# Contracting two of four modulation pieces off TensorE, and reordering the casts before the recurrence

### Which function is being tuned?

```python
mod = jax.nn.silu(c) @ w_ada[l] + b_ada[l]
shift, scale, gate = jnp.split(mod, 3, axis=-1)
h = rms_norm(x, g_pre[l]) * (1.0 + scale[:, None, :]) + shift[:, None, :]
proj = h @ w_in[l]
hq, hf, hi, hg, dq, dk, dv, dg, ma, mb = jnp.split(proj, split_idx, axis=-1)
...
log_f, k_in = ...  # from hf and lb_logits
o_a = hgrn2_chunked(hq, k_in, hi, log_f)  # then rms_norm, * silu(hg)
o_b = diff_attention(dq, dk, dv, lam)  # then rms_norm, * silu(dg)
y = jax.nn.sigmoid(ma) * (o_a @ w_branch_a[l]) + jax.nn.sigmoid(mb) * (o_b @ w_branch_b[l])
x = x + gate[:, None, :] * rms_norm(y @ w_out[l], g_post[l])
```

### Which lines change?

Pieces 2 and 3 are no longer contracted by TensorE. ScalarE multiplies tiles 0 to 4 of each by their elements of `silu(c)`, in place; VectorE multiplies and accumulates tiles 5 to 7; GpSimd adds the five products and VectorE's partial sum into `acc`. `mod_columns` then contracts over the partitions with a column of ones, as before. VectorE also takes one more transposed block from ScalarE. The casts of M6 and M7 go from VectorE to ScalarE, and the M7 subtraction moves ahead of M4's. In the last stage some semaphores are merged, with the same waits.

```diff
+LOAD_GROUP = [4, 4, 2, 4]
+PRODUCTS_ACT = 5
+PRODUCTS_DVE = KT - PRODUCTS_ACT
...
-        XT_ON_DVE = (4, 5, 6, 7)
+        XT_ON_DVE = (4, 5, 6, 7, 11)
...
+            def mod_sum(p):
+                for kk in range(1, PRODUCTS_ACT):
+                    pool.wait_ge(s_mpa, PRODUCTS_ACT * (p - 2) + kk + 1)
...
+                    pool.tensor_tensor(ada[p][0][:, :], ada[p][0][:, :], ada[p][kk][:, :], ALU.add).then_inc(s_mpg, 1)
...
+                pool.wait_ge(s_mpd, PRODUCTS_DVE * (p - 1))
+                pool.tensor_tensor(part(acc, p), ada[p][0][:, :], ada[p][PRODUCTS_ACT][:, :], ALU.add).then_inc(s_accp, 1)
...
             for v in range(8):
                 kh, j = divmod(v, 4)
+                if v == 4:
+                    mod_sum(2)
+                    mod_sum(3)
...
-            mod_rows(2, 0)
-            mod_rows(2, 1)
             for kk in (2, 3):
                 pe.wait_ge(s_bl, blocks_done(0, 0, kk))
                 for j in range(4):
                     first_product(j, 0, 0, kk)
-                    if kk == 2 and j == 1:
-                        mod_columns(2)
                 if kk == 2:
-                    mod_rows(3, 0)
-                    mod_rows(3, 1)
-            mod_columns(3)
+                    mod_columns(2)
...
                 last.then_inc(s_proj, 1)
+                if j == 0:
+                    mod_columns(3)
...
+            def mod_product(p, kk):
...
+                act.activation(ada[p][kk][:, :], ada[p][kk][:, :], ACT.Copy, scale=c_silu[:, kk:kk + 1]).then_inc(s_mpa, 1)
...
+            mod_product(2, 0)
+            mod_product(2, 1)
             x_out(10)
-            x_out(11)
...
                 x_out(n)
+            mod_product(2, 2)
+            mod_product(2, 3)
             block_high(2)
+            mod_product(2, 4)
             block_high(3)
             block_high(6)
+            mod_product(3, 0)
             block_high(7)
-            mod_out(2)
+            for kk in range(1, PRODUCTS_ACT):
+                mod_product(3, kk)
...
-            mod_out(3)
             act.wait_ge(s_mod, 4)
             blocks(12, 16)
+            act.wait_ge(s_t2, 4)
+            act.activation(b_hi[M6][:, :], b_raw[M6][:, :], ACT.Copy).then_inc(s_bhi[M6], 1)
...
             forget_scale(0, 0)
+            act.wait_ge(s_t3, 1)
+            act.activation(b_hi[M7][:, :], b_raw[M7][:, :], ACT.Copy).then_inc(s_bhi[M7], 1)
             first_out(1, 0)
             forget(0, 1)
...
+            def mod_partial(p, kk):
...
+                if first:
+                    dve.tensor_scalar(mine[:, :], mine[:, :], c_silu[:, kk:kk + 1], None, ALU.mult).then_inc(s_mpd, 1)
+                else:
...
+                    dve.scalar_tensor_tensor(out=mine[:, :], in0=ada[p][kk][:, :], scalar=c_silu[:, kk:kk + 1], in1=mine[:, :],
+                                             op0=ALU.mult, op1=ALU.add).then_inc(s_mpd, 1)
...
+            x_out(11)
             block_low(4)
             block_low(5)
+            mod_partial(2, 5)
+            mod_partial(2, 6)
             mod_piece(1)
             affine(2)
             affine(3)
+            mod_partial(2, 7)
...
             block_low(7)
+            for kk in range(PRODUCTS_ACT, KT):
+                mod_partial(3, kk)
...
-            dve.wait_ge(s_t2, 4)
-            dve.tensor_tensor(b_raw[M4][:, :], xq[1][0][:, :], b_raw[M6][:, :], ALU.subtract).then_inc(s_t4, 1)
-            dve.tensor_copy(b_hi[M6][:, :], b_raw[M6][:, :]).then_inc(s_bhi[M6], 1)
-            dve.wait_ge(s_t4, 1)
...
-            sum_low(M6, b_raw[M6])
+            dve.wait_ge(s_t2, 4)
             sum_low(M5, b_raw[M5])
             dve.wait_ge(s_proj, 4)
             dve.tensor_tensor(b_raw[M7][:, :], xq[1][1][:, :], xq[0][1][:, :], ALU.subtract).then_inc(s_t3, 1)
-            dve.wait_ge(s_t3, 1)
-            dve.tensor_copy(b_hi[M7][:, :], b_raw[M7][:, :]).then_inc(s_bhi[M7], 1)
+            dve.tensor_tensor(b_raw[M4][:, :], xq[1][0][:, :], b_raw[M6][:, :], ALU.subtract).then_inc(s_t4, 1)
+            dve.wait_ge(s_t4, 1)
+            sum_low(M6, b_raw[M6])
             sum_low(M7, b_raw[M7])
```

More of the change, by code:

```diff
@@ L349, in build @@
         s_xl = [sem(f"s_xl{n}") for n in range(NT)]
-        s_ada = [[sem(f"s_ada{p}_{g}") for g in range(KT // GROUP)] for p in range(len(PIECES))]
+        s_ada = [[sem(f"s_ada{p}_{g}") for g in range(KT // LOAD_GROUP[p])] for p in range(len(PIECES))]
+        s_mpa, s_mpd, s_mpg, s_accp = sem("s_mpa"), sem("s_mpd"), sem("s_mpg"), sem("s_accp")
         s_const = sem("s_const")
@@ L366, in build @@
         s_lb = sem("s_lb")
-        s_gain = sem("s_gain")
         s_dv = sem("s_dv")
@@ L419, in build @@
         s_y2s = sem("s_y2s")
-        s_ro = sem("s_ro")
-        s_rsqo = sem("s_rsqo")
         s_xr = [sem(f"s_xr{n}") for n in range(4)]
@@ L539, in load_mod @@
                     sp_.dma_start(ada[p][kk][:, :].rearrange("p (z f) -> p z f", z=2),
-                                  w_mod[kk * P:(kk + 1) * P, :, a * P:b * P]).then_inc(s_ada[p][kk // GROUP], 16)
+                                  w_mod[kk * P:(kk + 1) * P, :, a * P:b * P]).then_inc(s_ada[p][kk // LOAD_GROUP[p]], 16)
             load_x(0)
@@ L723, in weights @@
                     split(v, g, {M5: a11, M7: a21, M3: a12, M4: a22}[m])
+            partial = [0]
+            def mod_sum(p):
+                for kk in range(1, PRODUCTS_ACT):
+                    pool.wait_ge(s_mpa, PRODUCTS_ACT * (p - 2) + kk + 1)
+                    if partial[0]:
+                        pool.wait_ge(s_mpg, partial[0])
+                    pool.tensor_tensor(ada[p][0][:, :], ada[p][0][:, :], ada[p][kk][:, :], ALU.add).then_inc(s_mpg, 1)
+                    partial[0] += 1
+                pool.wait_ge(s_mpg, partial[0])
+                pool.wait_ge(s_mpd, PRODUCTS_DVE * (p - 1))
+                pool.tensor_tensor(part(acc, p), ada[p][0][:, :], ada[p][PRODUCTS_ACT][:, :], ALU.add).then_inc(s_accp, 1)
             for v in range(8):
                 kh, j = divmod(v, 4)
+                if v == 4:
+                    mod_sum(2)
+                    mod_sum(3)
                 ring_free(v)
@@ L921, in mod_columns @@
                 a, b = PIECES[p]
-                pe.wait_ge(s_acc, p + 1)
+                if p < 2:
+                    pe.wait_ge(s_acc, p + 1)
+                else:
+                    pe.wait_ge(s_accp, p - 1)
+                    pe.wait_ge(s_mod, p)
                 for z in range(2):
@@ L1135, in mod_out @@
                 act.activation(part(acc, p), mod_bank, ACT.Copy, scale=1.0 / 32).then_inc(s_acc, 1)
+            def mod_product(p, kk):
+                act.wait_ge(s_silu, 1)
+                act.wait_ge(s_ada[p][kk // LOAD_GROUP[p]], 16 * LOAD_GROUP[p])
+                act.activation(ada[p][kk][:, :], ada[p][kk][:, :], ACT.Copy, scale=c_silu[:, kk:kk + 1]).then_inc(s_mpa, 1)
             HI_OF = ((M1, M7), (M2, M3))
@@ L1525, in root_o @@
             def root_o(i):
-                act.wait_ge(s_ro, i + 1)
-                act.activation(r_o[:, i:i + 1], r_o[:, i:i + 1], ACT.Sqrt, scale=RS_HALF * RS_HALF).then_inc(s_rsqo, 1)
+                act.wait_ge(s_rx, i + 3)
+                act.activation(r_o[:, i:i + 1], r_o[:, i:i + 1], ACT.Sqrt, scale=RS_HALF * RS_HALF).then_inc(s_rsq, 1)
             y_high(STEPS + M2)
@@ L1591, in _ @@
             dve.tensor_scalar(gain_a, gain_a, RS_HALF, None, ALU.mult)
-            dve.tensor_scalar(gain_b, gain_b, (1.0 - LAM_INIT) * RS_HALF, None, ALU.mult).then_inc(s_gain, 1)
+            dve.tensor_scalar(gain_b, gain_b, (1.0 - LAM_INIT) * RS_HALF, None, ALU.mult).then_inc(s_lb, 1)
             def norm(half):
@@ L1629, in mod_piece @@
                 dve.wait_ge(s_mod, p + 1)
+            def mod_partial(p, kk):
+                dve.wait_ge(s_silu, 1)
+                dve.wait_ge(s_ada[p][kk // LOAD_GROUP[p]], 16 * LOAD_GROUP[p])
+                mine, first = ada[p][PRODUCTS_ACT], kk == PRODUCTS_ACT
+                if first:
+                    dve.tensor_scalar(mine[:, :], mine[:, :], c_silu[:, kk:kk + 1], None, ALU.mult).then_inc(s_mpd, 1)
+                else:
+                    dve.wait_ge(s_mpd, PRODUCTS_DVE * (p - 2) + kk - PRODUCTS_ACT)
+                    dve.scalar_tensor_tensor(out=mine[:, :], in0=ada[p][kk][:, :], scalar=c_silu[:, kk:kk + 1], in1=mine[:, :],
+                                             op0=ALU.mult, op1=ALU.add).then_inc(s_mpd, 1)
             LO_OF = ((M1, M7), (M2, M3))
@@ L1708, in _ @@
             dve.tensor_tensor(b_raw[M7][:, :], xq[1][1][:, :], xq[0][1][:, :], ALU.subtract).then_inc(s_t3, 1)
-            dve.wait_ge(s_t3, 1)
-            dve.tensor_copy(b_hi[M7][:, :], b_raw[M7][:, :]).then_inc(s_bhi[M7], 1)
+            dve.tensor_tensor(b_raw[M4][:, :], xq[1][0][:, :], b_raw[M6][:, :], ALU.subtract).then_inc(s_t4, 1)
+            dve.wait_ge(s_t4, 1)
+            sum_low(M6, b_raw[M6])
             sum_low(M7, b_raw[M7])
-            dve.wait_ge(s_gain, 1)
```

(9 more changed lines are left out.)

### What does the profiler show before the change?

How to read it: one execution, slowest core, us unless ns; L and a number is a source line. 1 busy time by engine, 2 the same in 40 slices (tenths; PEclk the granted TensorE clock), 3 DMA queues, 4 the chain that set the end, 5 groups by cost and what they waited for, 6 DMA issues and landing times. The chain is left out here.

```text
span 880.6 us, 13227 instructions
## 1 busy us (share of the span) xinstructions
PE 849.5 (96%) x4850; PEld 664.2 (75%) x4850; DVE 596.6 (68%) x713; ACT 457.1 (52%) x842; POOL 478.8 (54%) x363
## 2 busy tenths in 40 slices
PE   5997999999999999999999999999999999999997
PEld 3676887777777777876777777778788888887885
DVE  3759762788694998785896857996401265697665
ACT  4564323785444776435955437754455641333442
POOL 7034565355564545564455654666778712236884
PEclk9999999999999999999999999999999999999999
DMA  9902011102110110120120113151211561202222
GB/s 326 341 26 80 1 48 49 48 1 73 49 45 29 48 49 25 49 73 1 49 72 17 34 48 119 48 168 49 72 48 51 212 203 49 84 25 96 96 96 95
DMA packets 77762, 68.11 MB, mean 77 GB/s; under 512 B 3780, under 2 KB 69380, under 8 KB 77700
## 3 DMA queue, kind: packets, MB, share of 16 engines
q1 hardware_dynamic: 77584, 67.25, 24.1%
q10 hardware_dynamic: 116, 0.03, 0.0%
HBM read 58.88 MB, written 8.39 MB: 76 GB/s over the span
## 5 line engine op out<-in xcount | busy, mean ns | idle before, releaser
L681 POOL TENSOR_TENSOR w_lo<-w_raw,w_hi 128x512 fp32r<-128x512 f32 x140 | 190.2, 1360 | 249.2 <-ACT w_hi L1323 248.2
L1037 PE MATMUL pj<-b_hi,w_hi 128*128 128x512 f32 x712 | 298.3, 419 | 2.4 <-issue 1.3
L1039 PE MATMUL pj<-b_hi,w_lo 128*128 128x512 f32 x712 | 278.8, 392 | 0.0
L1038 PE MATMUL pj<-b_lo,w_hi 128*128 128x512 f32 x712 | 278.1, 391 | 0.0
L1037 PEld LDWEIGHTS pj<-b_hi,w_hi 128*128 128x128 f32 x712 | 133.8, 188 | 43.9 <-issue 12.7
L1039 PEld LDWEIGHTS pj<-b_hi,w_lo 128*128 128x128 f32 x712 | 133.6, 188 | 29.7
L1038 PEld LDWEIGHTS pj<-b_lo,w_hi 128*128 128x128 f32 x712 | 134.2, 188 | 25.5 <-issue 3.1
L1323 ACT ACTIVATE w_hi<-w_raw 128x512 fp32r<-128x512 f32 x132 | 82.8, 628 | 54.6 <-PE pj L1039 50.3
L662 POOL TENSOR_TENSOR w_raw<-w_raw,w_raw 128x512 f32<-128x512 f32 x66 | 96.5, 1462 | 2.9
L742 POOL TENSOR_TENSOR wb_lo<-wb_raw,wb_hi 128x512 fp32r<-128x512 f32 x16 | 22.7, 1425 | 63.6 <-ACT wb_hi L1393 63.6
L759 POOL TENSOR_TENSOR w_lo<-y_all,w_hi 128x512 fp32r<-128x512 f32 x24 | 39.8, 1679 | 15.0 <-ACT w_hi L1487 14.8
(11 more groups left out here) (307 smaller groups left out, 1621.9 us busy)
## 6 DMA issues: line engine op xcount, KB each, us to landing
w_raw<-in_w_in SPq DMA_DIRECT2D x96, 256.0 KB, 4.0
ada<-in_w_ada SPq DMA_DIRECT2D x32, 256.0 KB, 7.3
x_in<-in_x SPq DMA_DIRECT2D x8, 512.0 KB, 6.9
ada_g<-in_w_ada SPq DMA_DIRECT2D x8, 512.0 KB, 4.1
res<-in_x SPq DMA_DIRECT2D x8, 512.0 KB, 4.4
out_x<-rows_o SPq DMA_DIRECT2D x7, 512.0 KB, 2.9
o_kepta<-oa SPq DMA_DIRECT2D x4, 512.0 KB, 5.8
o_keptb<-ob SPq DMA_DIRECT2D x4, 512.0 KB, 2.7
```

The lines of the kernel that those rows point to most:

```text
L681: pool.tensor_tensor(w_lo[slot(v)][:, :], raw[:, :], w_hi[slot(v)][:, :].bitcast(F32), ALU.subtract).then_inc(s_wlo, 1)
L1037: pe.matmul(bank[:, :], wh, part(bh, kk), start=(fresh and kk == 0), stop=False, skip_group_check=True)
L1038: pe.matmul(bank[:, :], wh, part(bl, kk), start=False, stop=False, skip_group_check=True)
L1039: last = pe.matmul(bank[:, :], wl, part(bh, kk), start=False, stop=(kk == 3), skip_group_check=True)
```

### How long did it take before?

| what | us |
|---|---|
| median of three runs | 882.41 |
| lowest and highest of them | 879.53, 882.7 |
| the profiled execution's own time | 882.17 |
| its span in the profile | 880.6 |
| TensorE busy in the span | 849.5 |
| VectorE busy | 596.6 |
| GpSimd busy | 478.8 |
| ScalarE busy | 457.1 |
| TensorE busy in 80 to 90 us, of 10 (mean granted clock 0.78) | 5.29 |

### What did the forecast say?

TensorE was taken to bound the kernel, busy 849.5 of 880.6 us. At most 12.3 us removed, less 3 and 2 us of new waits, gave about 7 us net gain: 875.4 us, range 869.5 to 880 us.

### Did it help?

The edit cost 0.66% of the run time.

The changed kernel took 886.92 us (median of 4 runs, 886.2 to 887.65) against 881.19 us for the kernel before on the same chip (4 runs, 879.53 to 882.7). The ratio is 1.0066 with a 95% interval of 1.004 to 1.0091: slower by 5.7 us where 7 us less was forecast. The profiled execution took 886.36 us, its span is 884.8 us, 4.2 us longer than before.

What follows compares the result with a forecast made beforehand.

Steps and rivals of the forecast that it cites:

- the 1.77 us that the forecast went by: On GpSimd: time of one 128x512 operation while VectorE was busy, used to price the ten additions.
- the matmuls of two pieces (3.8 us): On TensorE: two blocks of 16 matmuls contracting pieces 2 and 3 go, 1.92 us each, 3.8 us together.
- a wait of 1.49 us for an eviction: On TensorE behind the second removed block: the wait for its sum's eviction, 1.49 us, goes too.
- wait 3 us for the second sum: On TensorE: second sum ready at about 53 us, TensorE there at about 50 us, 3 us new waiting.
- mostly in idle time: Ten products on ScalarE, six steps on VectorE, ten 128x512 additions on GpSimd, said to fall mostly in idle time.
- The 3.5 us of casts that VectorE was spared: On VectorE ahead of the recurrence's first product: two casts, 2.31 and 1.23 us, are removed.
- the largest gain of the sum: TensorE at 82 us: 4.71 us wait before the recurrence's first product, plus 0.8 and 1.5 us from low clock.
- the forecast's 2 us of waiting for the forget gate: TensorE's first recurrence block waits about 2 us, as ScalarE's M7 cast, ahead of the gate's second half, awaits VectorE's subtraction.
- The way to a slower end that the forecast named: GpSimd slows VectorE, sums and forget gate late, TensorE waits 10 us or more at low clock: 887 us; slower 0.07.

Runs made afterwards that it cites:

- the modulation part alone: The changed kernel with the casts of M6 and M7 and VectorE's order of sums put back as before: 885.18 us, ratio 1.0049.

### Why was the prediction wrong?

The main cause of the slower time is the ten additions of 128x512 that GpSimd was given on the way to the modulation of the last blocks of h. With VectorE's queue in one order, the kernel took 886.4 us with all ten and 879.1 us with eight of them left out; the kernel before took 881.5 us. They cost twice. The second sum is ready only at 55.3 us, while TensorE is there at 51.2 us. And VectorE is slowed beside them: in that pair of kernels the same two product steps took 3.24 us with ten additions and 1.65 us with two, and in the changed kernel the low part of a block took 1.75 us while GpSimd added and 0.68 us when it didn't. VectorE was busy for 16.5 of the 17 us from 38 to 55 us, against 9.75 us before.

The two are linked. An addition took GpSimd about 1.5 us, less than the 1.77 us that the forecast went by, yet the second sum came over 2 us later than forecast. By the traces it was late because the slowed VectorE held ScalarE up: ScalarE stood 4.17 us for a block that VectorE modulates, and its last four products, which GpSimd adds, began at 46.2 us; with eight additions left out and nothing else changed it stood 1.39 us there and they began at 42.9 us.

- That the matmuls of two pieces (3.8 us) and a wait of 1.49 us for an eviction would go was right.
- That TensorE, coming early, would wait 3 us for the second sum was right in kind: it waited 4.24 us, since the sum came at 55.3 us rather than 53 us. That the granted clock would fall behind this wait was not counted: in 50 to 60 us it was 0.76, against 0.83 before, and the eight columns behind the wait took 1.84 us, against 0.95 us for those of piece 2.
- That the products and additions would lie "mostly in idle time" is the step that failed. The sum priced the additions by GpSimd's own time and put what they do to VectorE at nothing. VectorE had little idle time once it shared it with GpSimd, and it takes its work in the order of the program. It reached the bias of piece 2 at 54.13 us (46.28 us before), though TensorE had done the columns at 47.0 us, and that of piece 3 at 61.56 us (55.25 us before). The modulation of the last blocks began at 62.83 us instead of 55.64 us, and VectorE's sums for M6 ended at 72.9 us instead of 67.8 us. The 3.5 us of casts that VectorE was spared were lost before the casts came up: it was free for the recurrence at 84.2 us, against 83.7 us.
- So the largest gain of the sum, a wait of 4.71 us on TensorE with the low clock behind it, did not come. The forecast set it ahead of the recurrence's first block; it stood ahead of the second, and the first had run at 77.14 us without a wait. In the changed kernel the first block began at 84.50 us, and the forecast's 2 us of waiting for the forget gate, behind ScalarE's casts, became 5.04 us there, because those casts wait for sums that were 5 us late. With the casts moved alone, and the sums on time, that wait was 1.32 us.
- That the casts would pay in themselves was wrong as well. With the casts moved alone, the kernel took 881.3 us, ratio 1.0001 (0.9983 to 1.0019): the 4.71 us wait went, but 1.32 and 2.40 us of new waits and a stretch of slower matmuls came in its place. The 2.4 us, ahead of the recurrence's fourth block, had no term in the forecast; they come in every kernel with the casts moved, with eight additions left out too (2.34 us), and not with the casts put back. So 7 us were not there to gain even with eight additions left out and both biases early: 879.1 us, ratio 0.9987 (0.9968 to 1.0006), is not clear of no gain. With the modulation part alone the kernel took 885.2 us, ratio 1.0049 (1.0034 to 1.0064), most of the loss.
- The way to a slower end that the forecast named, late sums, a slowed VectorE and a late forget gate, is what happened; a slower time was given a chance of only 0.07. The forecast had TensorE wait 10 us or more on this way; its waits from 40 to 110 us came to 13.55 us in all, none over 5.04 us. That the time named for it, 887 us, lies next to the measured 886.9 us is luck, since no sum stands behind it.

The order of VectorE's queue looked like the cause in the trace, since TensorE's wait was put down to VectorE's bias. It was not: with piece 2's bias moved up the kernel took 887.0 us, and the same wait, 3.90 us, was then put down to GpSimd's sum. The order counted only when eight additions were gone: 883.4 us in the order of the change, 879.1 us with both biases early.

Two things stay open. Leaving additions out makes the sum early and VectorE fast at once, so how the 7.3 us divide between the two was not tried. And whether the casts add to the loss of the modulation part (885.2 us without them, 886.9 us with them) is not settled, since the intervals overlap.

### What carries over to other kernels?

Work taken off the busiest engine is free only if the engine that receives it has its idle time in that very stretch, and in front of nothing that the busy engine will wait for: read the busy time and the queue order of the receiving engine there, not its share of the whole span (68% for VectorE here, and 57% in the stretch concerned before the change, 97% after). Give a helper engine its price twice, once for its own time and once for what it does to its neighbour. And when a wait ends at one engine, look for what comes in just behind it: here two results were ready at 55.32 and 55.34 us, and mending one of them gained nothing (887.0 against 886.9 us).

### What did the runs show of the hardware?

A very small VectorE operation can be held up nearly as long as a large one: the scale of piece 2, 128x2, took 1.03 us while GpSimd added and 0.16 us in the kernel before. It ended at 55.34 us, 0.02 us after GpSimd's addition, and that of piece 3, 1.05 us long, at 62.79 us, again 0.02 us after the end of an operation of GpSimd. So the two results at 55.3 us did not fall together by chance: the one was held until the other was done. The block modulation on VectorE, with one tile as its input, went from 0.54 to 1.50 us. ScalarE's casts of a block to its high part, 128x512, took 0.61 to 0.65 us in the changed kernel from 38 to 68 us and 0.61 to 0.63 us in the kernel before. The Trainium skill, page "SBUF — State Buffer", section "Who interferes with whom", says that a VectorE instruction with two SBUF inputs contends with a GpSimd instruction that reads SBUF, and that ScalarE waits on nobody. The trace agrees: 1.75 us against 0.68 us for VectorE's two-input subtraction, and no such difference in ScalarE's casts.
